# First products of an FFN interleaved, and the mixer's sequence products and scores in another order

## The edit

In an FFN, P1, P2 and P3 of the first pair are computed side by side: their first two tiles, then each one's third, then each one's fourth. The first weights of the fourth pair are split before the SiLU work, as those of the third pair were. In a mixer the first head's keys and values come between the two parts of its queries; the fifth channel block has a bank of its own and is split right behind the other four; the rotation of the first head's queries moves from GpSimd to VectorE; the second to fourth sequence products each stand one step earlier among the rough scores.

```diff
# TensorE
+            def first_products(g, nn, xupd0):
+                ext = TB - HALF
+                operands = {"P1": (ext, unit(0), second_half(h_hi, 0), second_half(h_lo, 0)),
+                            "P2": (ext, unit(1), second_half(h_hi, 1), second_half(h_lo, 1)),
+                            "P3": (HALF, unit(5), first_half(h_hi, 1), first_half(h_lo, 1))}
+                pe.wait_ge(s_loa, g + 1)
+                pe.wait_ge(s_xupd, xupd0 - 1)
+                pe.wait_ge(s_blo, nn + 1)
+                for arrived in ([0, 1], [2], [3]):
+                    for name, (cols, weights, xhi, xlo) in operands.items():
+                        if name == "P3" and 0 in arrived:
+                            pe.wait_ge(s_lo34, g + 1)
+                            pe.wait_ge(s_xupd, xupd0)
+                        for i in arrived:
+                            pe.wait_ge(s_hlo, nn * KT + 2 * i + (1 if name == "P1" else 2) + START)
+                            mm = product([bank(up_bank(g, name), 0, cols)], *weights[i], [xhi[i]], [xlo[i]],
+                                         i == 0, i == KT // 2 - 1)
+                        if KT // 2 - 1 in arrived:
+                            mm.then_inc(s_product, 1)
...
                 mixer_chunk(HEAD0_C)
                 pe.wait_ge(s_nlo, l * (QT + CT) + QT)
-                queries(hd0, 0, False)
-                pe.wait_ge(s_latsc, (l + 1) * 8)
-                queries(hd0, 0, True)
+                queries(hd0, 0, False).then_inc(s_qmm, 1)
                 pe.wait_ge(s_nlo, (l + 1) * (QT + CT))
                 pe.wait_ge(s_pastlo, (l + 1) * 2)
-                keys_values(0)
+                keys_values(0).then_inc(s_qmm, 1)
+                pe.wait_ge(s_latsc, (l + 1) * 8)
+                queries(hd0, 0, True).then_inc(s_chunk, 1)
...
-                    if t == 4:
-                        pe.wait_ge(s_uvlo, l * UNITS + 1)
                     for c in range(FT):
                         tok = slice(TOK[t], TOK[t] + P)
-                        mm = product([bank(t % 4, c * CHAN_W, (c + 1) * CHAN_W)], f_hi[:, c, tok], f_lo[:, c, tok],
+                        mm = product([bank(t, c * CHAN_W, (c + 1) * CHAN_W)], f_hi[:, c, tok], f_lo[:, c, tok],
                                      [bd_hi], [bd_lo], True, True)
...
                 sequence(0)
+                sequence(1)
                 pe.wait_ge(s_krhi, l + 1)
                 pe.wait_ge(s_uvlo, (l + 1) * UNITS)
                 rough(hd0, 0, 0)
                 turn_values(hd0)
                 rough(hd0, 1, 0)
-                sequence(1)
+                sequence(2)
                 rough(hd0, 2, 0)
                 rough(hd0, 3, 0)
-                sequence(2)
+                sequence(3)
                 rough(hd0, 4, 0)
-                sequence(3)
# ScalarE, FFN (VectorE has the same with lo_a)
                     if not first:
                         hi_34(g)
-                        if g == g0 + 1:
+                        if g - g0 in (1, 2):
                             hi_a(g + 1)
                         silu_of(g - 1)
-                    if following and g != g0 + 1:
+                    if following and g - g0 not in (1, 2):
                         hi_a(g + 1)
# ScalarE, mixer
                 queries(hd0)
-                keys(hd0, mixp, HEAD0_C)
                 weight_hi(c0 + SEQ_C)
                 for t in range(UNITS):
-                    if t == 4:
-                        act.wait_ge(s_out, (l + 1) * 32)
-                        split_queries(hd0)
-                        weight_hi(c0 + SEQ_C + 1)
                     if t < 4:
                         act.wait_ge(s_chan, l * 4 + t + 1)
                     else:
                         act.wait_ge(s_chunk, c0 + CHAN_C + 1 + CREDIT)
-                    nc.scalar.activation(uv_hi[:, t, :], bank(t % 4), ACT.Copy).then_inc(s_uvhi, 1)
+                    nc.scalar.activation(uv_hi[:, t, :], bank(t), ACT.Copy).then_inc(s_uvhi, 1)
+                weight_hi(c0 + SEQ_C + 1)
+                act.wait_ge(s_out, (l + 1) * 32)
+                keys(hd0, mixp, HEAD0_C)
                 values_copy(hd0)
+                split_queries(hd0)
# VectorE, mixer
                 weight_lo(c0 + SEQ_C)
-                for t in range(4):
+                for t in range(UNITS):
                     uv(t)
+                weight_lo(c0 + SEQ_C + 1)
+                dve.wait_ge(s_q32, hd0 + 1)
+                tt(rot[NOPE:QK], q32[QK:P], rope_tab[QK:P, :], ALU.mult).then_inc(s_rot, 1)
+                tt(q32[NOPE:QK], q32[NOPE:QK], rope_tab[NOPE:QK, :], ALU.mult).then_inc(s_rot, 1)
+                dve.wait_ge(s_rot, hd0 * 3 + 2 + START)
+                tt(q32[NOPE:QK], q32[NOPE:QK], rot[NOPE:QK], ALU.add).then_inc(s_rot, 1)
                 split_keys(hd0)
-                weight_lo(c0 + SEQ_C + 1)
-                uv(4)
                 maximum(hd0, 0)
```

More of the change, by code:

```diff
@@ L602, in rotate @@
                 pool.wait_ge(s_q32, hd + 1)
+                pool.wait_ge(s_rot, hd * 3 + START)
                 nc.gpsimd.tensor_tensor(rot[NOPE:QK], q32[QK:P], rope_tab[QK:P, :], ALU.mult).then_inc(s_rot, 1)
@@ L636, in _ @@
                     weight_sums(pair)
-                for h in range(HEADS):
+                for h in range(1, HEADS):
                     rotate(l * HEADS + h)
@@ L778, in p1 @@
                     pe.wait_ge(s_loa, g + 1)
-                    start = g == g0
                     c, first, _ = chunk_of(g)
@@ L782, in p1 @@
                         pe.wait_ge(s_xupd, xupd0 + KT * c - 1)
[L783 to L786, removed]
+                    up_product(g, "P1", ext, unit(0), second_half(h_hi, 0), second_half(h_lo, 0))
                 def cycle(g, following, c, n):
@@ L793, in p3 @@
                         up_product(g, "P3", HALF, unit(5), first_half(h_hi, 1), first_half(h_lo, 1))
-                    up_product(g, "P2", ext, unit(1), second_half(h_hi, 1), second_half(h_lo, 1),
-                               (lambda i: pe.wait_ge(s_hlo, nn * KT + 2 * i + 2 + START)) if start else None)
                     if start:
-                        p3()
+                        first_products(g, nn, xupd0)
+                    else:
+                        up_product(g, "P2", ext, unit(1), second_half(h_hi, 1), second_half(h_lo, 1))
                     pe.wait_ge(s_los, g + 1)
@@ L871, in ffn_step @@
                     tiles = range(FIRSTS[step][c], FIRSTS[step][c + 1])
-                    p1(g0 + tiles[0])
+                    if c:
+                        p1(g0 + tiles[0])
                     for n, t in enumerate(tiles):
@@ L1005, in queries @@
                     mm = product([out], *w_tile(s, k), [qn_hi[:, k, cols]], [qn_lo[:, k, cols]], k == 0, k == QT - 1)
-                mm.then_inc(s_qmm, 1)
+                return mm
             def keys_values(s):
@@ L1014, in keys_values @@
                                  [cn_lo[:, c, n * n1:(n + 1) * n1] for n in range(2)], c == 0, c == CT - 1)
-                mm.then_inc(s_chunk, 1)
+                return mm
             def turn_values(hd):
@@ L1090, in attend @@
                     mixer_chunk_of(mixp, c1)
-                    queries(hd + 1, c1 % 2, False)
-                    queries(hd + 1, c1 % 2, True)
+                    queries(hd + 1, c1 % 2, False).then_inc(s_qmm, 1)
+                    queries(hd + 1, c1 % 2, True).then_inc(s_qmm, 1)
                 scores(0)
@@ L1100, in attend @@
                     pe.wait_ge(s_rowc, hd + 1)
-                    keys_values(c1 % 2)
+                    keys_values(c1 % 2).then_inc(s_chunk, 1)
                 values(2)
@@ L1517, in queries @@
                 nc.scalar.activation(q32[:, 0:384], bank(4, 0, 384), ACT.Copy, scale=SCALE)
-                act.wait_ge(s_qmm, hd * 2 + 2)
+                if hd % HEADS:
+                    act.wait_ge(s_qmm, hd * 2 + 2)
+                else:
+                    act.wait_ge(s_chunk, 2 * (hd // HEADS * MIX_PAIRS) + HEAD0_C + 1 + CREDIT)
                 nc.scalar.activation(q32[:, 384:T], bank(3, 256, 512), ACT.Copy, scale=SCALE).then_inc(s_q32, 1)
@@ L1528, in both @@
                     return v.rearrange("p (a n) -> p a n", a=2)
-                act.wait_ge(s_chunk, 2 * mixp + n + 1 + CREDIT)
+                if hd % HEADS:
+                    act.wait_ge(s_chunk, 2 * mixp + n + 1 + CREDIT)
+                else:
+                    act.wait_ge(s_qmm, hd * 2 + 2)
                 act.wait_ge(s_st, (hd - 1) * 7 if hd else 0)
@@ L2020, in uv @@
                     dve.wait_ge(s_uvhi, l * UNITS + t + 1)
-                    lo_of(uv_lo[:, t, :], bank(t % 4), uv_hi[:, t, :]).then_inc(s_uvlo, 1)
+                    lo_of(uv_lo[:, t, :], bank(t), uv_hi[:, t, :]).then_inc(s_uvlo, 1)
                 inverse(nn)
```

## The computation

```python
def _layer(x, mod, p, ...):
    h = _rmsnorm(x, norm_ffn1) * (1 + sc1) + sh1
    x = x + 0.5 * g1 * (silu(h @ wg) * (h @ wu)) @ wd            # FFN, D_FF = 2816
    h = _rmsnorm(x, norm_mix) * (1 + sc2) + sh2
    x = x + g2 * _mixer(h, ...)
    h = _rmsnorm(x, norm_ffn2) * (1 + sc3) + sh3
    return x + 0.5 * g3 * (silu(h @ wg2) * (h @ wu2)) @ wd2

def _mixer(h, ...):
    f_in, q_lat, ckv, krope, g_f, g_a = split(h @ w_in)
    fr = real(fft2(f_in in 4 groups of 64, over tokens and channels))   # as products with DFT matrices
    q = rmsnorm(q_lat) @ w_uq                                    # 8 heads, 64 + 32 rotary
    k, v = split(concat(rmsnorm(ckv), ctx_ckv) @ w_ukv)
    o = softmax(q @ k.T) @ v @ w_attn_proj
    return (sigmoid(g_f) * (fr @ w_four) + sigmoid(g_a) * o) @ w_out
```

## The kernel as it stood

| | |
|---|---|
| time, median of 3 (lowest to highest) | 2784.03 us (2779.68 to 2784.66) |
| profiled execution, its own time / its span | 2774.98 / 2773.2 us |
| TensorE matmuls busy | 2699.1 us, 97% |
| VectorE busy | 2004.6 us, 72% |
| ScalarE busy | 1214.5 us, 44% |
| GpSimd busy | 645.8 us, 23% |
| mean granted TensorE clock | 0.997 |

### Its profile

The page is one execution under the profiler, slowest core; times in us unless marked ns, Lnnn a source line. Parts: engine busy times, 40 slices in busy tenths (PEclk is TensorE's granted clock), DMA queues, the critical chain, the costliest instruction groups (busy, mean ns, idle before and its releaser), DMA issues. The chain is left out here.

```text
span 2773.2 us, 44497 instructions
## 1 busy us (share of the span) xinstructions
PE 2699.1 (97%) x17878; PEld 2535.2 (91%) x17878; DVE 2004.6 (72%) x2648; ACT 1214.5 (44%) x1910; POOL 645.8 (23%) x323
## 2 busy tenths in 40 slices
PE   6999999999999999999999999999999999999997
PEld 3999999977799999999989999999778999999997
DVE  6878778766544788887988778787664358776866
ACT  5523434556522543343564335355563235443433
POOL 1322323012100123232322413210220003242240
PEclk9999999999999999999999999999999999999998
DMA  6444432210121243423334444322101222212312
GB/s 232 153 144 160 149 118 71 76 56 25 43 81 65 92 163 118 129 95 106 100 103 153 133 158 145 101 75 67 46 26 63 74 64 84 92 65 81 105 48 77
DMA packets 86444, 273.00 MB, mean 98 GB/s; under 512 B 8736, under 2 KB 10016, under 8 KB 86112
## 3 DMA queue, kind: packets, MB, share of 16 engines
q1 hardware_dynamic: 84800, 265.60, 28.7%
q10 hardware_dynamic: 1440, 4.56, 0.4%
HBM read 267.21 MB, written 2.92 MB: 97 GB/s over the span
## 5 line engine op out<-in xcount | busy, mean ns | idle before, releaser
L624 POOL TENSOR_TENSOR sums_raw<-raw_pairs 128x1024 f32<-128x1024 f32 x88 | 241.5, 2744 | 1616.0 <-DVE weights_lo L1679 1039.7
L652 PE MATMUL ps<-h_hi,weights_hi 128*128 128x322 f32 (+1 forms) x1408 | 446.2, 317 | 19.3 <-DVE h_lo L1679 8.7
L656 PE MATMUL ps<-h_hi,weights_lo 128*128 128x322 f32 (+1 forms) x1408 | 437.9, 311 | 0.0
L654 PE MATMUL ps<-h_lo,weights_hi 128*128 128x322 f32 (+1 forms) x1408 | 437.2, 311 | 0.0
L1679 DVE TENSOR_TENSOR weights_lo<-sums_raw,weights_hi 128x1024 fp32r<-128x1024 f32 (+2 forms) x296 | 329.4, 1113 | 57.9 <-ACT weights_hi L1212 26.6
L652 PE MATMUL ps<-t_hi,weights_hi 128*128 128x322 f32 (+1 forms) x1056 | 332.3, 315 | 0.5 <-DVE h_lo L1679 0.5
L656 PE MATMUL ps<-t_hi,weights_lo 128*128 128x322 f32 (+1 forms) x1056 | 328.0, 311 | 0.0
L654 PE MATMUL ps<-t_lo,weights_hi 128*128 128x322 f32 (+1 forms) x1056 | 327.2, 310 | 0.0
L652 PE MATMUL ps<-a_hi,weights_hi 128*128 128x320 f32 x1408 | 324.0, 311 | 0.9 <-DVE tmp L1852 0.9
L654 PE MATMUL ps<-a_lo,weights_hi 128*128 128x320 f32 x1408 | 320.9, 309 | 0.0
L656 PE MATMUL ps<-a_hi,weights_lo 128*128 128x320 f32 x1408 | 320.9, 309 | 0.0
(11 more groups left out here) (272 smaller groups left out, 5681.4 us busy)
## 6 DMA issues: line engine op xcount, KB each, us to landing
raw_pairs<-in_w_up SPq DMA_DIRECT2D x87, 1024.0 KB, 4.9
wm<-in_w_mod SPq DMA_DIRECT2D x88, 512.0 KB, 4.0
raw<-in_w_merge SPq DMA_DIRECT2D x32, 704.0 KB, 4.0
sums_raw<-in_w_down SPq DMA_DIRECT2D x56, 384.0 KB, 3.2
wm<-in_w_mod SPq DMA_DIRECT2D x80, 256.0 KB, 3.2
sums_raw<-in_w_down SPq DMA_DIRECT2D x64, 320.0 KB, 3.0
raw<-in_w_in SPq DMA_DIRECT2D x16, 512.0 KB, 3.7
raw<-in_w_out SPq DMA_DIRECT2D x16, 512.0 KB, 3.5
```

The source lines that it names most:

```text
L624: nc.gpsimd.tensor_tensor(sums_raw[:, UNIT:3 * UNIT].rearrange("p (s c) -> p s c", s=2), w.rearrange("p (s c) -> p s c", s=2)[:, :, 0:UNIT ...
L652: nc.tensor.matmul(out, whi, v, start=first, stop=False)
L654: nc.tensor.matmul(out, whi, v, start=False, stop=False)
L656: mm = nc.tensor.matmul(out, wlo, v, start=False, stop=last)
```

## On the chip

The edit hardly moved the run time (+0.29%).

The changed kernel took 2788.89 us (median of 11, 2785.25 to 2790.35); the kernel before, on the same chip, 2779.84 us (11 runs, 2778.20 to 2784.66). The ratio is 1.0029, 95% interval [1.0021, 1.0036]: 0.29% or 8.1 us slower (the two medians differ by 9.1 us).

The account below looks back on a forecast made before the run. The prediction took TensorE, busy for 97% of the span, to bound the kernel. Its sum, +7.2 - 4.5 = about +2.5 us, led to a forecast of 2786 us, between 2779 and 2793.

Parts of the forecast that it names:

- The waits in the mixers: TensorE's idle before sequence products and the prompt's: 8.7 us per mixer where the trace has 5.1, about 3.6 us lost.
- The terms that it gave for the third product: Mixers, third product's wait: maximum 0.96, memsets 0.91, cast 0.6, split 1.2 us, 1.1 us covered; about 3.0 us idle.
- The term of the sum: Both mixers: longer waits of TensorE around the moved sequence products, counted as 7.2 us lost.
- the term that stood at nothing: Mixers: the prediction named no loss of TensorE's clock and counted no time for one.
- Interleaving an FFN's first products: FFN starts: reaching P6 1.3 us sooner only moves the wait to the differences from VectorE; counted 0.
- Splitting the fourth pair's first weights earlier: FFNs, fourth pair: should take most of the 6.1 us of late waits for weights_lo; 4.5 us gained.
- The sum: Whole kernel: +7.2 us for the mixers less 4.5 us for the FFNs, about +2.5 us.
- a change within 0.2%: Whole kernel: time within 0.2% (5.6 us) of the kernel before, chance 0.58.
- a loss of over 0.2%: Whole kernel: slower by over 0.2% (5.6 us), chance 0.25.

## Afterwards

### Why the kernel became slower, and what of the prediction held

**Main cause.** In each mixer the second to fourth sequence product were moved one place forward among the rough scores. TensorE then had nothing left to do ahead of the third and the fourth while VectorE took row maxima of scores just made, did other small work and only then split that product's own weights. TensorE stood idle for 2.77 and 3.52 us before them, and its granted clock fell from 2.4 to 1.2 GHz, in the first mixer for all but the start of the third product and for the whole fourth, in the second mixer for part of both. They took 4.45 and 5.29 us in the first mixer, where 2.85 us is their length at full clock. With only these two products put back the kernel took 2779.10 us, as before (ratio 0.9998); with only this order put into the kernel before it was 0.62% slower than that kernel (2799.14 us). With 9 and 12 useless matmuls inside the waits, so that TensorE's idle was cut to about 0.7 us while VectorE's weights came no sooner for it, it took 2780.96 us (1.0005) against the 2788.89 us of the change. So most of the loss, 6.7 us by the two ratios and 7.9 us by the medians, is the lower clock behind the idle. The longer waits by themselves leave a kernel level with the one before, whose own mixers can lose some clock as well (below).

**The waits in the mixers: right in place, somewhat too dear.** The prediction counted 1.7 us before the first product, 3.0 before the third, 3.3 before the fourth and 0.7 before the prompt's, 8.7 us where the kernel before has 5.1. The trace shows 1.23, 2.77, 3.52 and 0.71, together 8.2 us. Every wait stands where it was forecast, and its chain on VectorE (maximum, memsets or queries, split of the weights) is the one named. The terms that it gave for the third product add up to 2.6 us, not to its 3.0. The term of the sum was 7.2 us for both mixers; with the clock held up they grew by 5.1 us, 3.0 in the first and 2.1 in the second, where the kernel before had one more wait, of 1.17 us, that the change removed.

**The clock: the step that was missing.** The prediction took every matmul at full clock and priced idle at its own length. In the two profiled executions the mixers grew by 7.1 and 4.9 us, 12.0 together. With the waits kept and the clock held up they were 444.5 us each, so 4.1 and 2.9 us, 6.9 together before rounding, are clock, and 5.1 us are waits: the term that stood at nothing was the larger one. The page "TensorE: Matmul & The Clock Gate" of the Trainium skill says of this clock, in its part on the HAM clock gate, that "the default state is throttled, and activity releases the throttle". The trace agrees: the clock fell with idle, and activity that computed nothing held it up. The same page gives, under "Wait — 56ns, not 53.3ns?", 426.7 ns from start to start for 512 columns in the slow state, and the trace has 0.43 us; for the fast state it gives 215.7 ns where the trace has 0.23 us, and here the measurement counts.

**Why 12 us in the traced mixers are 8 us in the times.** The profiled execution of the kernel before took 2774.98 us, below all of its 11 timed runs and all 38 timed later beside the experiments (lowest 2775.50 us), and its mixers ran at full clock. In two other kernels with the old mixers, traced once each, these took 444.2 and 444.3, and 444.7 and 445.0 us, not 441.5 and 442.4, and in one of them the granted clock was 0.76 in a window where the kernel before had 1.00. So the old order too can lose some 2 to 3 us a mixer to the clock. So far the kernel before's profile flattered it. The new order took 447.4 to 449.7 us in four mixers of two kernels, 448.3 us in the mean, against 444.6 us for the four of the two relatives: 3.7 us a mixer or 7.4 us for both, which fits the measured 8 us. There is no trace of a second execution of the kernel before itself, so that it loses its clock there in other executions rests on the two relatives.

**Interleaving an FFN's first products: right for three FFNs, not for the first.** The prediction said that P6, the product behind them, waits for the same low parts of the differences, so that reaching it sooner only moves the wait, and counted nothing for all four FFNs from a pause seen in the second. P6's last tile starts 8.99 us behind the second FFN's first product before and after, 9.80 us in the third, and 8.99 and 9.38 us in the fourth. In the first FFN it started 12.79 us behind it before and 11.07 us after. There nothing waited at P6's last tile in the kernel before: a wait of 3.07 us for h_lo and slow products had made it late. Matmuls of 322 or 320 columns start 0.27 us apart there until 52.15 us, and 0.15 us apart behind it; in the changed kernel, where the 3.07 us of idle are gone, they turn fast at 46.84 us. In the four traced kernels with interleaved first products the first FFN took 464.5 to 464.8 us, in the four without 466.3 to 467.6 us, so 1.6 to 3.1 us were gained where the prediction had none. In the whole FFN part alone (2782.01 us, ratio 1.0005) nothing of it is left.

**Splitting the fourth pair's first weights earlier: wrong.** The prediction counted 4.5 us gained from waits for weights_lo. They rose instead, from 6.1 to 9.9 us. With this edit alone they were 8.1 us: the wait had moved from the fourth pair's start to the fifth's and grown from 0.87 to 1.21 us in the second FFN, and the time was 2782.42 us (ratio 1.0008, interval 0.9998 to 1.0018). The rest of the rise came with the interleaving, which needs P3's weights sooner: a new wait of 0.76 us stands 2.7 us behind the second FFN's first product, and one of 1.15 us at the fourth FFN's start. The step that failed is the assumption that a wait taken away at one pair does not come back at the next. The trace shows where the wait went; why it grew there was not tried.

**The sum.** Forecast was +7.2 for the mixers less 4.5 for the FFNs, 2.7, called about +2.5 us, with a change within 0.2% as the likeliest outcome and a loss of over 0.2%, which came, at one chance in four. Measured was about +8 us. The time lay in the range, but the change was forecast too small, because the mixers' clock was left out and the gain at the fourth pair was not real. That 2786 us stand so near the measured 2788.89 us is luck in part: the forecast was added to 2784.03 us, the median of the first three runs of the kernel before, and all 11 runs have a median of 2779.84 us.

### What to carry to other kernels

When products on TensorE are moved ahead of small work that another engine waits for, follow that engine's own queue as well: if the moved product's operand is made behind that small work, the two engines wait for each other in turn. Price a new idle stretch of some microseconds in a busy TensorE not by its length alone but by the slower matmuls behind it, and read the granted clock window by window, not as the mean of the span (0.997 and 0.992 here). Check it against the spacing of the matmuls too: for 43 to 48 us of the kernel before the view gives a granted clock of 1.00, though matmuls of 322 columns start 0.27 us apart there and 0.15 us apart later. Advancing one piece of an engine's queue can just move a wait to the next piece; count a gain only if the last wait of the stretch goes. And look at every place where the change acts: one FFN's trace, read for all four, hid a gain in the first.

### What the hardware showed unexpectedly

A kernel whose TensorE is busy for 97% of the span still loses its clock inside: after idle of 1.23 us, 5.6 us of products, 1.6 us of scores and transposes and idle of 2.77 us, the granted clock was 0.69, 0.65 and 0.66 in three windows of 5 us. Extra matmuls that shortened the idle to 0.71 and 0.74 us kept it at 1.00 from 590 to 605 us and bought 7.9 us by the medians. It does not take the new order's long waits either: in the kernel with the FFN part alone, whose mixers have the old order, the granted clock was 0.56 from 580 to 585 us of its first mixer, behind and between idle stretches of 1.37, 1.94 and 0.84 us, and the first sequence product's matmuls start 0.43 us apart there. The loss differs between executions and mixers of one kernel: in the changed kernel's trace the third product took 4.45 us in the first mixer and 4.21 us in the second (1958.93 to 1963.14), the fourth 5.29 and 4.36 us (1967.52 to 1971.88).
